# x as four contiguous blocks by token half, loaded in four transfers instead of sixteen

**Trace summary.** One profiled execution on the slowest core, in us unless ns is written; L12 is line 12 of the kernel. 1 busy time (PEld: TensorE's weight loads), 2 busy tenths in 40 slices (PEclk: granted clock), 3 DMA queues, 4 the chain that ended last, 5 costly groups with the idle time before them and its releaser, 6 DMA issues.

```text
span 858.8 us, 14196 instructions; the slowest of 8 cores (846.9 to 858.8 us)
## 1 busy us (share of the span) xinstructions
PE 776.2 (90%) x5184; PEld 357.9 (42%) x5184; DVE 343.5 (40%) x577; ACT 305.7 (36%) x525; POOL 111.4 (13%) x140
## 2 busy tenths in 40 slices
PE   1157999879999999999999999989999999999994
PEld 0022445534444444444444444544444444444441
DVE  3155455756722222222235636675731221111143
ACT  3235236666721111132134336577731111111211
POOL 1010170310000100101110043310000000001100
PEclk9997999989999999999999999999999999999998
DMA  8979495597638987559989182676439352329993
GB/s 192 159 202 159 74 155 117 93 158 152 108 61 156 166 155 141 94 106 148 154 140 173 14 141 50 125 124 123 76 73 180 66 98 51 67 42 151 146 214 116
DMA packets 33538, 105.68 MB, mean 123 GB/s; under 512 B 2240, under 2 KB 2752, under 8 KB 33216
## 3 DMA queue, kind: packets, MB, share of 16 engines
q0 software_dynamic: 27712, 92.22, 64.3%
q1 hardware_dynamic: 5760, 12.55, 4.2%
HBM read 191.72 MB, written 5.24 MB: 229 GB/s over the span
## 4 chain that ended last, share of the span: by engine, by line
PE 78%; DMA 11%; DVE 4%; issue 3%; ACT 2%; POOL 1%; SPq 1%; DVEq 0%; ACTq 0%; POOLq 0%
PE ps L457 46%; PE ps L769 18%; PE ps L734 4%; PE ps L510 3%; DMA xT_sb<-xT 3%; DMA wring<-w_ada 3%; DMA wring<-w_wo 2%; DMA wring<-w_vv 1%; DMA wring<-w_rq 1%; PE ps L583 1%; DVE ntmp L1101 1%; PE ps L438 1%; PE ps L464 1%; PE ps L446 1%; DVE xT_sb L1313 1%
## 5 line engine op out<-in xcount | busy, mean ns | idle before, releaser
L457 PE MATMUL ps<-hT,wring 128*128 128x512 bf16 x1984 | 445.8, 381 | 10.4 <-DMA wring<-w_rk 7.3
L457 PEld LDWEIGHTS ps<-hT,wring 128*128 128x128 bf16 x1984 | 191.8, 98 | 245.6 <-issue 21.4
L769 PE MATMUL ps<-arena,wring 128*128 128x512 bf16 x704 | 152.6, 379 | 0.0
L1323 DVE TENSOR_TENSOR arena<-ps,arena 128x512 bf16<-128x512 f32 x88 | 60.9, 692 | 229.3 <-PE ps L457 228.4
L1029 ACT ACTIVATE arena<-ps 128x512 f32<-128x512 f32 x88 | 52.6, 598 | 237.5 <-PE ps L457 237.4
L769 PEld LDWEIGHTS ps<-arena,wring 128*128 128x128 bf16 x704 | 68.9, 98 | 83.0
L1313 DVE SCALAR_TENSOR_TENSOR xT_sb<-ps,mod,xT_sb 128x512 f32<-128x512 f32 x64 | 48.0, 750 | 136.4 <-PE ps L769 109.9
L808 ACT ACTIVATE sqb<-xT_sb 128x512 bf16<-128x512 f32 x80 | 47.1, 622 | 119.0 <-DVE xT_sb L1313 110.4
L734 PE MATMUL ps<-yTm,wring 128*128 128x512 bf16 x256 | 60.2, 390 | 5.2 <-DMA wring<-w_wo 4.5
L826 ACT ACTIVATE hT<-ntmp,mod 128x512 bf16<-128x512 f32 x64 | 43.1, 712 | 31.0 <-DVE ntmp L1101 30.5
L1398 POOL DMA_DIRECT2D wring<-w_ffi x22 | 15.7, 714 | 286.4 <-PE ps L438 218.8
(11 more groups left out here) (136 smaller groups left out, 534.7 us busy)
## 6 DMA issues: line engine op xcount, KB each, us to landing
wring<-w_ada POOLq DMA_DIRECT2D x24, 1024.0 KB, 14.9
wring<-w_ffi POOLq DMA_DIRECT2D x22, 1024.0 KB, 9.9
wring<-w_ffo POOLq DMA_DIRECT2D x32, 704.0 KB, 8.4
wring<-w_dg POOLq DMA_DIRECT2D x4, 1088.0 KB, 14.6
xT_sb<-xT SPq DMA_DIRECT2D x16, 256.0 KB, 12.4
wring<-w_wo POOLq DMA_DIRECT2D x4, 1024.0 KB, 15.0
yT<-xT_sb SPq DMA_DIRECT2D x16, 256.0 KB, 3.5
wring<-w_rk POOLq DMA_DIRECT2D x2, 1024.0 KB, 21.0
```

The source lines that it names most:

```text
L457: ins = e.matmul(pst[:], lhsT=wv_kt(kt), rhs=hT[:, kt, HS[half]], start=(kt == 0), stop=(kt == 7))
L769: ins = e.matmul(pst[:], lhsT=wv[:, j, :], rhs=act[:, j, HS[half]], start=(j == 0), stop=(j == 21))
L1323: e.tensor_tensor(out=act[:, j, HS[half]], in0=big.of('Up', l, j, half)[:], in1=sgt[:, n % 2, :], op=ALU.mult).then_inc(big.by_dve.mark('U ...
```

**Old kernel.**

- time, median of 3 runs: 858.09 us (857.74 to 858.34)
- the profiled execution: its own time, its span on the slowest core: 860.33 us, 858.8 us
- spans of the 8 cores: 846.9 to 858.8 us
- busy: TensorE, VectorE, ScalarE, GpSimd: 776.2, 343.5, 305.7, 111.4 us
- chain that ended last: TensorE, DMA, VectorE: 78%, 11%, 4%
- of that chain: DMA xT_sb<-xT, wring<-w_ada, wring<-w_rq: 3%, 3%, 1%
- x loads: 16 of 256 KB, median from issue to landing: 12.4 us

**Computes.**

```python
def _rms_norm(x, g):
    y = x * lax.rsqrt(jnp.mean(x * x, axis=-1, keepdims=True) + EPS)
    return y * g

def _layer(x, mod, ...):                       # DEPTH = 2 layers, d_model = 1024
    sh1, sc1, ga1, sh2, sc2, ga2 = jnp.split(mod, 6, axis=-1)
    h = _rms_norm(x, g_norm1) * (1.0 + sc1) + sh1
    proj = h @ w_in                            # conv, gMLP, pooling and retention groups
    ...
    x = x + ga1 * (jnp.concatenate([ya, yb, yc, yd], axis=-1) @ w_out)
    h = _rms_norm(x, g_norm2) * (1.0 + sc2) + sh2
    gt, up = jnp.split(h @ w_ffn_in, 2, axis=-1)
    return x + ga2 * ((jax.nn.silu(gt) * up) @ w_ffn_out), s_new

# mod = silu(c) @ w_ada[l] + b_ada[l]; after the layers: y = _rms_norm(x, g_final)
```

**Modification.** In DRAM, x is laid out by the host as four contiguous blocks of 1 MB, [4, 128, 2048]: two blocks (tiles 0 to 3 and 4 to 7) for each token half, each partition's row 8 KB long. Each block is one transfer. In SBUF x is kept as [128, half, kt, 512]; all readers and writers of x address it so, with the same 128x512 operands. The ScalarE squares and the two weight loads wait for the block that holds their tile; the weight loads now name the first block of a half, where they named tile 4. The output's stores keep their form.

```diff
-    d_x = dram_in("xT", [1024, 1024])
+    d_x = dram_in("xT", [4, 128, 2048])
-        xT = T("xT_sb", [128, 8, 1024], F32)
+        xT = T("xT_sb", [128, 2, 8, 512], F32)
-        x_in = [[Sig(prog, "x_in%d_%d" % (half, kt), 16) for kt in range(8)] for half in range(2)]
+        x_in = [[Sig(prog, "x_in%d_%d" % (half, q), 16) for q in range(2)] for half in range(2)]
 def x_ready(e, l, w, half, kt):
-                e.wait_ge(x_in[half][kt].sem, x_in[half][kt].at())
+                e.wait_ge(x_in[half][kt // 4].sem, x_in[half][kt // 4].at())
 def act_sq(e, l, w, half, kt):          # and likewise wherever x is read or written
-            e.activation(out=sqb[:, kt, :], in_=xT[:, kt, HS[half]], func=AF.Square)...
+            e.activation(out=sqb[:, kt, :], in_=xT[:, half, kt, :], func=AF.Square)...
 def gpsimd(e):
                 if i == 1:
-                    e.wait_ge(x_in[0][4].sem, x_in[0][4].at())
+                    e.wait_ge(x_in[0][0].sem, x_in[0][0].at())
                 elif chunks[i] == ('rq', 0):
-                    e.wait_ge(x_in[1][4].sem, x_in[1][4].at())
+                    e.wait_ge(x_in[1][0].sem, x_in[1][0].at())
 def sync(e):
-            for kt in range(8):
-                e.dma_start(out=xT[:, kt, HS[0]], in_=xTd[:, kt, HS[0]]).then_inc(x_in[0][kt].mark(), 16)
+            for q in range(2):
+                e.dma_start(out=xT[:, 0, 4 * q:4 * q + 4, :], in_=d_x[q], max_dma_last_dim=8192).then_inc(x_in[0][q].mark(), 16)
...
-                    for kt in range(8):
-                        e.dma_start(out=xT[:, kt, HS[1]], in_=xTd[:, kt, HS[1]]).then_inc(x_in[1][kt].mark(), 16)
+                    for q in range(2):
+                        e.dma_start(out=xT[:, 1, 4 * q:4 * q + 4, :], in_=d_x[2 + q], max_dma_last_dim=8192).then_inc(x_in[1][q].mark(), 16)
 def _host_prepare(inp):
-        m = dict(xT=np.ascontiguousarray(xs.T), ...)
+        blocks = xs.reshape(2, 512, 2, 4, 128).transpose(0, 2, 4, 3, 1)
+        m = dict(xT=np.ascontiguousarray(blocks).reshape(4, 128, 2048), ...)
```

More of the change, by code:

```diff
@@ L807, in act_sq @@
                 e.wait_ge(solo.full.sem, solo.full.at('stats', l, w, 0))
-            e.activation(out=sqb[:, kt, :], in_=xT[:, kt, HS[half]], func=AF.Square).then_inc(sq_done.mark(l, w, half, kt), 1)
+            e.activation(out=sqb[:, kt, :], in_=xT[:, half, kt, :], func=AF.Square).then_inc(sq_done.mark(l, w, half, kt), 1)
         def act_table(e, func):
@@ L1100, in dve_scale @@
                 e.wait_ge(h_done.sem, h_done.at(l, w, half - (kt < 4), (kt - 4) % 8))
-            e.scalar_tensor_tensor(out=ntmp[:, kt % 4, :], in0=xT[:, kt, HS[half]], scalar=modA_l[l][:, 8 * w + kt:8 * w + kt + 1],
+            e.scalar_tensor_tensor(out=ntmp[:, kt % 4, :], in0=xT[:, half, kt, :], scalar=modA_l[l][:, 8 * w + kt:8 * w + kt + 1],
                                    in1=rs_n[:, half, :], op0=ALU.mult, op1=ALU.mult).then_inc(n_done.mark(l, w, half, kt), 1)
@@ L1106, in dve_final @@
                 e.wait_ge(rs_done.sem, rs_done.at(2, 0, half))
-            e.scalar_tensor_tensor(out=xT[:, kt, HS[half]], in0=xT[:, kt, HS[half]], scalar=spc('gF', kt), in1=rs_n[:, half, :],
+            e.scalar_tensor_tensor(out=xT[:, half, kt, :], in0=xT[:, half, kt, :], scalar=spc('gF', kt), in1=rs_n[:, half, :],
                                    op0=ALU.mult, op1=ALU.mult).then_inc(x_final.mark(half, kt), 1)
@@ L1312, in dve_residual @@
             e.wait_ge(big.full.sem, big.full.at(name, l, half, ct))
-            e.scalar_tensor_tensor(out=xT[:, ct, HS[half]], in0=pst[:], scalar=mod_l[l][:, gate + ct:gate + ct + 1],
-                                   in1=xT[:, ct, HS[half]], op0=ALU.mult, op1=ALU.add).then_inc(big.by_dve.mark(name, l, half, ct), 1)
+            e.scalar_tensor_tensor(out=xT[:, half, ct, :], in0=pst[:], scalar=mod_l[l][:, gate + ct:gate + ct + 1],
+                                   in1=xT[:, half, ct, :], op0=ALU.mult, op1=ALU.add).then_inc(big.by_dve.mark(name, l, half, ct), 1)
         def dve_ffn(e, l):
@@ L1458, in sync @@
             e.dma_start(out=sp[:, 0:small_cols], in_=d_sp[:, 0:small_cols]).then_inc(sp_in.mark(), 16)
-            xTd = d_x.rearrange("(kt p) t -> p kt t", p=128)
-            for kt in range(8):
-                e.dma_start(out=xT[:, kt, HS[0]], in_=xTd[:, kt, HS[0]]).then_inc(x_in[0][kt].mark(), 16)
+            for q in range(2):
+                e.dma_start(out=xT[:, 0, 4 * q:4 * q + 4, :], in_=d_x[q], max_dma_last_dim=8192).then_inc(x_in[0][q].mark(), 16)
             e.dma_start(out=sp[:, small_cols:NS], in_=d_sp[:, small_cols:NS]).then_inc(tab_in.mark(), 16)
@@ L1480, in sync @@
                     e.wait_ge(x_final.sem, x_final.at(half, kt))
-                    e.dma_start(out=yTd[:, kt, HS[half]], in_=xT[:, kt, HS[half]]).then_inc(y_out.mark(half, kt), 16)
+                    e.dma_start(out=yTd[:, kt, HS[half]], in_=xT[:, half, kt, :]).then_inc(y_out.mark(half, kt), 16)
             e.wait_ge(st_out.sem, st_out.at(DEPTH - 1))
@@ L1638, in _host_prepare @@
         spc[:, o:o + n] = edge
-        m = dict(xT=np.ascontiguousarray(xs.T), sp32=spc, spbf=bfp, tabs=tabs, s0=np.ascontiguousarray(s0))
+        blocks = xs.reshape(2, 512, 2, 4, 128).transpose(0, 2, 4, 3, 1)
+        m = dict(xT=np.ascontiguousarray(blocks).reshape(4, 128, 2048), sp32=spc, spbf=bfp, tabs=tabs, s0=np.ascontiguousarray(s0))
         m.update(wts)
```

**Estimate beforehand.** The prediction took the kernel to be bound by transfers up to the queries and by TensorE from there on. Its sum was 858.1 - 2.0 (second gate) - 0.4 (first gate) = 855.7 us, range 853.2 to 858.2.

**Effect.** The edit hardly moved the run time (-0.16%).

The changed kernel takes 856.56 us against 857.38 us (medians of 22 executions each). The ratio is 0.9984 (95% interval 0.9977 to 0.9992), 1.4 us faster; it leaves out executions disturbed by a lower clock on a whole die, which the medians still hold, and so is the figure to go by. On another chip the same two kernels gave 0.9979 (0.9969 to 0.9989), 1.8 us.

A forecast was written before the change was run, and what follows sets the result against it.

The forecast's parts named there:

- The bytes stay the same, so longer rows alone gain little: Loads up to the queries: bytes unchanged and DMA engines full for most of that stretch, so longer rows alone gain little.
- The second gate counts most, 2.0 us: Wait of w_rq for half 1 of x: opening earlier lands w_rq 0.9 to 3.6 us earlier; 2.0 us taken.
- The first gate gives 0.4 us: Second w_ada chunk's wait: opening earlier closes most of the 20 to 22 us DMA hole, bringing all behind forward 0.4 us.
- TensorE can't use more than 2.4 us: Before the queries: half 1's last statistics matmul ends at 68.31, queries go at 70.71, capping w_rq's useful lead at some 2.4 us.
- The rival, that 8 KB rows delay the keys: 8 KB rows take DMA share from w_rk; keys start some 4 us later, kernel about 860.0 us; chance of slower 0.06.
- The rest runs as before, but earlier: From the queries on: TensorE bounds the kernel, so everything runs as before but earlier; no further gain counted.

**Why the prediction was right on the time, and wrong on where it came from.**

**The main cause.** The change is worth 1.4 to 1.8 us of 858, as the weights that the first layer waits for come earlier. In the traces the fourth `w_ada` chunk lands at 39.5 and 39.8 us, where the kernel before has 42.6 in both of its traces, and the queries start 2.9 to 3.3 us earlier. That lead stands at the fourth chunk already: from its landing to the queries it is 26.0 and 26.3 us before, 26.2 and 25.8 after. So it comes from the loads of x and `w_ada` at the start, and not from the gate of `w_rq`. It takes x being out of the way early and the weight queue staying full, together: with that queue kept full by leaving out its first gate, and x still in sixteen transfers, the kernel is 1.8 us slower. The two DMA queues get equal numbers of packets through (400 to 401 in 12 us of the kernel without the first gate and with 2 KB rows of x, 121 to 117 in 6 us of the changed one), so the length of a row sets x's share of the bytes: with 8 KB rows and two transfers half 0 of x has landed by 15.6 us, beside the first `w_ada` chunk, which is in use only at 21.4 us instead of 16.9 and isn't missed. Behind it three more chunks stand ready. The Trainium skill, "DMA: Bandwidth & Descriptors", section "Queues, rings and completion order", says that each DMA engine goes round its queues packet by packet; the even counts of both traces agree with it.

The same lead in the engines' own account, from the packets of all 8 cores in the first trace of either kernel up to the landing of the fourth chunk, divided by 16 engines: idle time from 4 us on falls from 1.3 to 0.1 us, the weights' packets take 26.8 us instead of 29.5 (a full one some 405 ns instead of 443), and those of SyncE's queue 10.3 instead of 9.4. That is 37.2 against 40.2 us, the 3 us. The closed holes are thus the smaller part, 1.2 us. The larger part, weight packets 9% shorter, has no shown cause. Long rows are not needed for it: a full weight packet takes 405 ns with four transfers of 2 KB rows too, and 414 ns in both slower kernels, with the first gate put early or left out. All of these issue the second `w_ada` chunk earlier than the kernel before; whether that is the reason stays open.

**"The bytes stay the same, so longer rows alone gain little": right on x, wrong on what rows do.** x itself got no cheaper: the packets of its half 0 take 7.7 us of the engines instead of 7.2. But the rows decide who waits. The changed kernel with 2 KB rows has half 0 landed at 27.0 us instead of 15.6, the fourth chunk at 41.2 and the queries at 67.4 us instead of 65.7. In the time it stays 1.2 us faster than before, inside the interval of the whole change, so as far as the time can tell most of the gain is had without the long rows, and what they add is shown in the traces alone.

**"The second gate counts most, 2.0 us": mis-sized.** The second gate is the wait of `w_rq` for half 1 of x, which the change moves from the fifth of eight tiles to the first of two blocks. It gave little that shows: from the landing of the fourth `w_ada` chunk to the queries the traces have 26.2 and 25.8 us, where they had 26.0 and 26.3 before. With `w_rq` put behind the second block and all else as changed, the gain falls to 0.7 us (ratio 0.9992, 0.9983 to 1.0001) and this stretch takes 27.3 us. That gate waits for all of half 1, longer than the one before the change did, so the 0.7 to 1.1 us that it costs are more than the change of the gate has to be worth. The changed kernel with this gate at five eighths of half 1, as it was, was not run. The step that failed is that a block lands when half of the bytes have moved. The first block of half 1 lands at 52.9 us and the second at 55.4, so the gate opens 2.5 us before half 1 is through. Before, the fifth tile landed at 56.7 us and the last at 58.7, 2.0 us before. The new gate thus gains 0.5 us on the end of x, where the prediction had 0.9 to 3.6 us at the landing of `w_rq`. The first packets of `w_rq` follow its issue by 1.4 to 3.0 us, 1.9 in the mean, so the engines still run empty: the hole moved and shrank only from 2.3 to 1.7 us. `w_rq` also takes 11 us to land instead of 10, which uses up the 0.5 us.

**"The first gate gives 0.4 us": too small for what the part holds.** The first gate is the wait of the second `w_ada` chunk for half 0 of x. That term counted the hole between 20 and 22 us alone, where the engines' idle time up to the fourth chunk was 1.3 us, and had nothing for the shorter weight packets. In its place stand the 2.8 to 3.1 us that the fourth chunk comes earlier. With the gate of `w_rq` made later than it ever was, the rest of the change still keeps 0.7 us in the time, and 2.2 us in the trace at the fourth chunk. The gate by itself is not the reason: moved from tile 4 to tile 1 in the kernel before it makes the kernel 2.2 us slower, left out there 1.8 us slower; moved to the second block in the changed kernel it leaves the gain at 1.4 us.

**"TensorE can't use more than 2.4 us", as the statistics of half 1 come first: right as a limit, though it moved.** The queries now follow the last statistics matmul of half 1 at once (66.64 plus 0.59, queries from 67.23 on core 3). That matmul itself came forward by 1.1 us there and by 2.3 us in the mean, as did the landing of `w_rk`, whose keys TensorE takes ahead of it (49.0 us instead of 51.5).

**The rival, that 8 KB rows delay the keys, fell:** the keys start at 49.3 us in the mean instead of 51.8.

**"The rest runs as before, but earlier": holds in the traces.** From the queries to the end it is 783.7 and 784.0 us before, 784.0 and 783.3 after. Still, the lead of 2.9 to 3.3 us in the traces stands against 1.4 to 1.8 us measured. The two traced executions of the kernel before are long ones: 860.3 and 861.8 us against means of 857.4 and 858.3 on their chips, while those of the changed kernel (856.2 and 856.2) lie within 0.5 us of their means. So part of the traces' lead seems to belong to the executions that were traced. Whether chance or the recording made them long was not tried.

**The number.** The forecast gain of 2.4 us is above the measured 1.4 to 1.8, and its closeness owes something to luck: one term was too large and the other too small. The range, 853.2 to 858.2 us, also holds the 857.4 us of the kernel before, so it could not tell a gain from none. By size the outcome, 0.16% on the one chip and 0.21% on the other, lies at the border between "faster", which had the chance 0.60, and "within 0.2%", which had 0.34.

**What to carry to other kernels.**

When two DMA queues share the engines and take turns by packet, the row length of a transfer is its weight in the share: issue the transfer that must be through first in few pieces, and give it rows as long as its rival's. Here the few pieces, with the gates that go with them, gave 1.2 us of the 1.4 to 1.8 without the long rows, whose part shows in the traces alone. An order between two queues is then better had by that share than by a gate that lets the other queue run dry, but opening the gate without the longer rows starves the short-row queue and all that stands behind it, tables included. Before crediting a gate, look at when its block truly lands, and not at when its share of the bytes should have moved; and when a run takes a gate back, see that it is the old gate again and not a later one.

**What was not expected of the hardware.**

Cores 0 and 1, 2 and 3, 4 and 5, 6 and 7 go in pairs: one core of each pair ends behind the other, by 7.3 us in the median and by 4.8 to 9.5 us in four of five pairs of the executions here, and which one it is changes. Spans of the changed kernel's first trace:

```profile
core 0: 852.3 us, clock 0.988
core 1: 844.3 us, clock 0.991
core 2: 847.8 us, clock 0.990
core 3: 854.6 us, clock 0.972
core 4: 852.9 us, clock 0.988
core 5: 847.1 us, clock 0.993
core 6: 844.5 us, clock 0.992
core 7: 853.7 us, clock 0.989
```

Cores 0 and 1 show part of how. Their first matmul of the output projection (start us, us, what, idle before), and then core 0's stretches around it:

```profile
184.63 1.91 PE L734 MATMUL ps<-yTm,wring 128*128 128x512 bf16 x4 [4.04 <-DMA wring<-w_wo]
```

```profile
179.08 1.89 PE L734 MATMUL ps<-yTm,wring 128*128 128x512 bf16 x8 [1.46 <-DMA wring<-w_wo]
```

```profile
176.00:183.00 7.00, 4.59 (x51) 2.11 (x49) 4.25 (x9) 5.33 (x9) 1.43 (x2) 1.00 1.06 171
183.00:190.00 7.00, 5.37 (x14) 2.03 (x16) 0.75 (x1) 1.40 (x3) 0.00 (x0) 0.52 1.02 166
```

Core 0 waits 4.0 us for `w_wo`, core 1 only 1.5; in its longer wait the clock granted to core 0 falls to the lower of its two levels (0.52 of 2.4 GHz over 183 to 190 us, thus mostly 1.2 GHz), with 14 matmuls in that stretch, while core 1 stays at 1.00. The other three pairs do alike: in this trace and in the first one of the kernel before, the later core of each pair, and it alone, is granted the lower clock for 3.4 to 6.9 us from about 183 to 189 us on, and it starts its first output matmul 4.1 to 7.2 us behind its partner. In further traces some of the later cores keep the full clock there (core 5 in the second trace of the changed kernel). Where the clock falls, the later core pays for a late weight twice. Most of its lag at the end is there already. The kernel's time is the slowest of four such cores. "HBM Reference" of the Trainium skill, section "Specifications (TRN2)", says that the two cores of a pair share the bandwidth of one memory domain; no run here had a core alone, so that this makes the pairs is not shown.
